# Per-half matmul groups issued as one operation, and one square activation per row block, in a four-layer convolution and recurrence trunk

## The chip, the cores and the metric

The kernel runs on one Trainium2 chip. The program is one launch on its eight cores; each core takes one of the eight batch elements, and the cores exchange nothing. The metric is the device time of the slowest core in microseconds (us), lower is better.

## The reference

The input is (8, 2048, 1024) in float32. Four residual layers follow each other, even, odd, even, odd, and a last normalization:

```python
for layer in range(4):
    h = h + mixer(rmsnorm(h, g), ...)     # even_mixer or odd_mixer
return rmsnorm(h, final_norm)
# rmsnorm: x * rsqrt(mean(x*x over the 1024 features) + 1e-6) * g
```

The even mixer projects 1024 features to 5 x 1024. One group goes through sigmoid gating, a causal depthwise convolution of 31 taps, a layer norm and two SiLU; the other is a causal running mean over 2, 4, 8 or 16 positions minus the value, a grouped 256 x 256 product and a SiLU gate. Both together are projected from 2048 back to 1024. The odd mixer projects to 2 x 1536, runs a causal convolution of 4 taps, two gates `r` and `i` (a 128 x 128 product per head, 12 heads, and a sigmoid), the scan h[t] = a[t] h[t-1] + b[t] with a = exp(-8 r softplus(-lambda)), a SiLU gate, and a projection from 1536 to 1024.

## The kernel before

The residual `H` stays in SBUF for the whole program: features on 128 partitions in 8 blocks (`kc`), 2048 positions along the free dimension, float32. Each layer is worked in two halves of 1024 positions (`hh`). A half is a list of steps. An even half has 8 pooling steps, 8 convolution steps (a1), 8 gate steps (a2) and 8 output steps (`mo`); an odd half has 12 head steps (`m`) and 8 output steps. A step has a weight load by DMA (three buffers `WS`), a `head`, sometimes a `tail`, and `deferred` parts that run one or two steps later. The loop at the end of `build_program` writes them out: head, then norm, then the pending `deferred` of the step before, then tail, then `deferred2` of two steps before. Nothing reorders this list: each engine executes its own part of it in this order.

Synchronization is by hand in the class `Prog`. `P.op` (L75) takes the function that issues instructions, the keys it reads and the keys it writes. It puts the waits ahead of the first instruction of that function, and one semaphore increment on the last one. So a consumer waits for the end of the whole operation, never for one instruction inside it. PSUM has eight banks of 512 float32, used as four pairs in rotation (`pspair`); the keys are ("ps", bank).

A result of 1024 positions needs two banks. `mm` (L245) and `mm_part` (L254) issue the accumulation group of one bank, so nearly every product is two operations, n = 0 and n = 1, with the same reads. Every consumer on ScalarE (`act`, L270) and VectorE reads both banks at once, `psw(p)` with the keys `pk(p)`.

Two places differ in structure from that. The first is `rms_stats` (L364), which stands at the start of each normalization. It squares the 8 blocks of `H` on ScalarE into `SQR` and sums over partitions with a matmul against a matrix of 1/1024 (`onesR`), accumulating in one pair of banks. `SQR` is one buffer of 1024 columns whose halves have keys of their own:

```python
act(SQR[:, tl(n)], H[...], AF.Square, [("H", kc, hh)], [("SQ", n)])      # n = 0, then n = 1
e.matmul(psb(p, n), onesR[:], SQR[:, tl(n)], start=(kc == 0), stop=(kc == KC - 1))
```

Then come Ln and Exp on ScalarE, and eight VectorE operations that write `HN` (L284). `rms_stats` runs ten times: at the very start, seven times inside the output steps (the norm of the next half stands in the queues behind the head of `mo` = 0, field `ofirst`), and twice at the end for the final norm. They are called stages 0 to 9 here, in order of time. Their matmuls are at L371 in the profile.

The second is the pair of gate products in the odd `deferred`: `pr` and `pi` for r and i, in the order pr bank 0, pi bank 0, pr bank 1, pi bank 1, four operations of one matmul each. ScalarE then takes tanh of `pr` (`TR`), tanh of `pi` (`TI`), two exponentials, a Relu and a square root with a table load on each side of it; VectorE multiplies (`TI`), writes `TX` and `XCB` of the next head (`tail`), scans (L650), gates `Y`, and copies the next `XR` (L288), for which TensorE's convolution matmuls of the tail wait. The gate matmuls read `XCB` (tile `UB` in the profile).

Of the kernel before, what the change touches and what calls it, by code (L numbers as in the profile page):

```python
# [167 lines left out]
def build_program(layers, do_final_norm):  # L168
# [13 lines left out]
    with ExitStack() as st:  # L182
# [63 lines left out]
        def mm(p, n, pairs, reads):  # L246
# [117 lines left out]
        def rms_stats(hh):  # L364
            p = pspair()
            for kc in range(KC):
                for n in range(2):
                    act(SQR[:, tl(n)], H[:, kc, hh * TH + n * NT:hh * TH + (n + 1) * NT], AF.Square, [("H", kc, hh)], [("SQ", n)])
                for n in range(2):
                    def fn(e, kc=kc, n=n):  # L370
                        return e.matmul(psb(p, n), onesR[:], SQR[:, tl(n)], start=(kc == 0), stop=(kc == KC - 1))  # L371
                    P.op("pe", fn, reads=["onesR", ("SQ", n)], writes=[("ps", 2 * p + n)])
            t, tk = tmpw()
            act(t, psw(p), AF.Ln, pk(p) + ["DERe"], [tk], bias=dc(112))
            act(ST[:, 2, :], t, AF.Exp, [tk], ["RS"], scale=-0.5)
# [5 lines left out]
                    ALU.mult, ALU.mult, [("H", kc, hh), "RS", "cvec"], [("HN", kc)])  # L381

        def inproj(p, slot, c0):
            for n in range(2):
                mm(p, n, [(WS[slot][:, c0 + kc * 128:c0 + (kc + 1) * 128], HN[:, kc, tl(n)]) for kc in range(KC)],
                   [("W", slot)] + [("HN", kc) for kc in range(KC)])

        steps = []

        def even_half(j, hh):  # L390
# [7 lines left out]
            for g in range(4):  # L398
                w = POOL_WINDOWS[g]
                gp = g % 2  # L400
                for hf in range(2):
# [45 lines left out]
                    def deferred(slot, buf, g=g, gp=gp):  # L447
                        for e_ in range(2):
                            pp = pspair()
                            for n in range(2):  # L450
                                mm(pp, n, [(WS[slot][:, 2048 + h2 * 256 + e_ * 128:2048 + h2 * 256 + (e_ + 1) * 128],
                                            Dv(h2)[:, tl(n)]) for h2 in range(2)],
                                   [("W", slot), ("Dp", 0), ("Dp", 1)])
# [8 lines left out]
            for ca in range(8):  # L462
# [30 lines left out]
                def tail(slot, buf, ca=ca):  # L493
                    ub = UB[buf]
                    pc = pspair()
                    ubk = [("UB", buf, "pad"), ("UB", buf, "d")]
                    for n in range(2):
                        mm(pc, n, [(DG[buf][:, k - DVE_TAPS, :], ub[:, 2 + n * NT + k:2 + n * NT + k + NT])
                                   for k in range(DVE_TAPS, CONV_K)], [("DG", buf)] + ubk)
# [55 lines left out]
            for mo in range(8):  # L555
                def dma(slot, mo=mo):
                    load_w(slot, [(0, 2048, woe[j, mo])])

                def head(slot, buf, mo=mo):
                    if mo == 0:  # L560
                        P.fence(("REG", "E"))
                    po = pspair()
                    obox[mo] = po
                    for n in range(2):
                        pairs = [(WS[slot][:, (8 + kc) * 128:(9 + kc) * 128], YBv(kc)[:, tl(n)]) for kc in range(8)]
                        pairs += [(WS[slot][:, kc * 128:(kc + 1) * 128], YAv(kc)[:, tl(n)]) for kc in range(6)]
                        mm_part(po, n, pairs, [("W", slot)] + [("YA", kc) for kc in range(6)] + [("YB", kc) for kc in range(8)],
                                first=True, last=False)

                def deferred2(slot, buf, mo=mo):  # L570
                    po = obox[mo]
                    for n in range(2):
                        pairs = [(WS[slot][:, kc * 128:(kc + 1) * 128], YAv(kc)[:, tl(n)]) for kc in (6, 7)]
                        mm_part(po, n, pairs, [("W", slot), ("YA", 6), ("YA", 7)], first=False, last=True)
                    hs = H[:, mo, hh * TH:(hh + 1) * TH]
                    tt("dve", hs, psw(po), hs, ALU.add, pk(po) + [("H", mo, hh)], [("H", mo, hh)])
                steps.append(dict(dma=dma, head=head, deferred=deferred2, flush=(mo == 0), ofirst=(mo == 0)))

        def odd_half(j, hh):
# [7 lines left out]
            for m in range(NHEAD):  # L587
# [30 lines left out]
                def tail(slot, buf, m=m):  # L618
                    xr = XRv(buf)
                    pc = pspair()  # L620
                    for n in range(2):
                        mm(pc, n, [(DG[buf][:, k, :], xr[:, 5 + n * NT + k:5 + n * NT + k + NT]) for k in range(4)],
                           [("DG", buf), ("XR", buf, "pad"), ("XR", buf, "d")])
                    ts("dve", TXv(buf), psw(pc), cv(ob + O_CCB + m), None, ALU.add, None, pk(pc) + ["cvec"], [("TX", buf)])
                    ts("dve", XCBv(buf), psw(pc), cv(ob + O_CCB + m), None, ALU.add, None, pk(pc) + ["cvec"], [("XCB", buf)])

                def deferred(slot, buf, m=m):
                    TR, TRk = TMP[:, 0, :], ("TMP", 0)
                    ti = 1 if buf == 0 else 3
                    TI, TIk = TMP[:, ti, :], ("TMP", ti)  # L630
                    TE, TEk = TMP[:, 2, :], ("TMP", 2)
                    pr, pi = pspair(), pspair()
                    for n in range(2):
# [25 lines left out]
            for mo in range(8):  # L659
# [3 lines left out]
                def head(slot, buf, mo=mo):  # L663
                    if mo == 0:
                        P.fence(("REG", "E"))
                    po = pspair()
                    oobox[mo] = po
                    for n in range(2):
                        mm_part(po, n, [(WS[slot][:, kc * 128:(kc + 1) * 128], Yv(kc)[:, tl(n)]) for kc in range(NHEAD - 2)],
                                [("W", slot)] + [("Y", kc) for kc in range(NHEAD - 2)], first=True, last=False)  # L670

                def deferred2(slot, buf, mo=mo):
                    po = oobox[mo]
                    for n in range(2):
                        mm_part(po, n, [(WS[slot][:, kc * 128:(kc + 1) * 128], Yv(kc)[:, tl(n)]) for kc in (NHEAD - 2, NHEAD - 1)],
                                [("W", slot), ("Y", NHEAD - 2), ("Y", NHEAD - 1)], first=False, last=True)
# [164 lines left out]
```

How the kernel before makes its waits and increments, by code:

```python
        def emit(e, wl=wl, fn=fn, sh=sh, inc=inc, n=n):  # L101
            for (h, v) in wl:
                e.wait_ge(h, v)
            r = fn(e)
            if isinstance(r, (list, tuple)):
                assert len(r) == n
                for x in r:
                    x.then_inc(sh, inc)
            else:
                assert n == 1
                r.then_inc(sh, inc)
# [21 lines left out]
        def emit(e, wl=wl):  # L133
            for (h, v) in wl:
                e.wait_ge(h, v)
```

## Time and profile before

| | us |
|---|---|
| runs of the kernel before, median of 2 | 2391.1 (2387.8 and 2394.4) |
| the profiled execution, its own time | 2384.98 |
| span of its slowest core, first to last instruction | 2383.4 |
| spans of the eight cores | 2367.1 to 2383.4 |
| TensorE matmuls busy in that span | 1978.6 |
| VectorE, ScalarE, GpSimd busy | 1478.1, 1105.0, 291.0 |

The profile is of core 5, the slowest. L-numbers are lines of the kernel before; where a helper issues an operation the line is the helper's (L251: the matmul in `mm`, L260: the one in `mm_part`, L270: every activation, L273: `tt`, L277: `ts`, L284: `stt`, L288: copies). "A <- B" in a list of waits says that A's engine sat idle until B was done.

### The profile page before, as it was taken

What the parts mean: (1) busy time and instruction counts of PE and PEld (TensorE: products, weight loads), DVE (VectorE), ACT (ScalarE), POOL (GpSimd) and SP (SyncE); (2) the same over time, 40 slices, a digit from 0 to 9 for tenths busy, and PEclk for the clock granted to TensorE, in tenths of its full rate; (3) what the DMA queues carried; (4) which work ended last, traced back from release to release, by engine and by line L of the source; (5) the groups of instructions that cost most, each with busy time, mean ns of one, the idle gap of its engine ahead of it and who ended that gap; (6) DMA issues with size and microseconds to landing.
All of it is one profiled execution on the core that took longest, in us unless ns stands there. A gap on an engine that the chain in (4) does not pass through costs nothing.

```text
span 2383.4 us, 24167 instructions; the slowest of 8 cores (2367.1 to 2383.4 us)
## 1 busy us (share of the span) xinstructions
PE 1978.6 (83%) x8256; PEld 848.5 (36%) x8256; DVE 1478.1 (62%) x1274; ACT 1105.0 (46%) x1659; POOL 291.0 (12%) x483
## 2 busy tenths in 40 slices
PE   1989889999898778877899989999989877787774
PEld 0434334444343333333344433444434332333231
DVE  2577762777735775577548776367773477547743
ACT  2364251544324774477435425055432467436733
POOL 0111001200002110221021100120000211022200
PEclk9999989999989888988899999999998988798885
DMA  7321034411323222422252113532122322132224
GB/s 177 51 45 27 14 54 80 66 27 27 48 48 56 46 34 34 62 45 34 34 83 39 28 22 49 84 59 35 27 45 44 59 41 40 31 62 41 37 47 141
DMA packets 58520, 120.50 MB, mean 51 GB/s; under 512 B 5024, under 2 KB 13216, under 8 KB 58400
## 3 DMA queue, kind: packets, MB, share of 16 engines
q0 software_dynamic: 53504, 101.73, 27.1%
q1 hardware_dynamic: 4896, 17.23, 2.4%
q8 instruction: 68, 1.11, 0.2%
q14 instruction: 52, 0.43, 0.1%
HBM read 212.26 MB, written 8.39 MB: 93 GB/s over the span
## 4 chain that ended last, share of the span: by engine, by line
PE 54%; DVE 18%; ACT 13%; issue 10%; DMA 4%; SPq 0%; DVEq 0%; ACTq 0%; POOL 0%; POOLq 0%
PE psall L251 36%; PE psall L260 14%; ACT TMP L270 7%; PE psall L371 3%; DVE R L650 2%; DVE TMP L273 2%; ACT L270 2%; DVE R L273 2%; DVE TMP L284 2%; ACT DG L360 2%; DVE DG L277 2%; DVE HN L284 1%; ACT SQR L270 1%; DVE UB L277 1%; DVE UB L273 1%
## 5 line engine op out<-in xcount | busy, mean ns | idle before, releaser
L251 PE MATMUL psall<-HN,WS 128*128 128x512 bf16 x4096 | 913.6, 383 | 17.2 <-DVE HN L284 12.3
L251 PEld LDWEIGHTS psall<-HN,WS 128*128 128x128 bf16 x4096 | 404.2, 99 | 518.6 <-issue 50.2
L260 PE MATMUL psall<-R,WS 128*128 128x512 bf16 x1792 | 422.6, 399 | 38.4 <-ACT TMP L270 18.9
L251 PE MATMUL psall<-UB,DG 128*128 128x512 bf16 x1472 | 326.5, 381 | 44.5 <-DVE UB L273 44.5
L284 DVE SCALAR_TENSOR_TENSOR TMP<-UB,cvec_s,TMP 128x1024 f32<-128x1024 bf16 x224 | 287.7, 1284 | 24.2 <-DVE TMP L277 0.5
L270 ACT ACTIVATE R<-psall 128x1024 f32<-128x1024 f32 x112 | 114.4, 1022 | 372.1 <-PE psall L251 359.1
L260 PEld LDWEIGHTS psall<-R,WS 128*128 128x128 bf16 x1792 | 180.3, 102 | 281.0 <-issue 96.1
L270 ACT ACT_TABLE_LOAD x125 | 160.4, 1283 | 255.4 <-PE psall L251 198.3
L251 PE MATMUL psall<-DG 128*128 128x512 bf16 x384 | 128.7, 496 | 129.4 <-DVE DG L288 120.7
L251 PEld LDWEIGHTS psall<-UB,DG 128*128 128x128 bf16 x1472 | 141.7, 97 | 229.9 <-issue 63.3
L360 ACT ACTIVATE DG<-ident,cvec_s 128x128 bf16<-128x128 bf16 x736 | 219.2, 390 | 0.0
L273 DVE TENSOR_TENSOR H<-psall,H 128x1024 f32<-128x1024 f32 x64 | 77.3, 1222 | 212.4 <-PE psall L260 212.4
L270 ACT ACTIVATE TMP<-psall 128x1024 f32<-128x1024 f32 x64 | 65.3, 1020 | 261.2 <-PE psall L251 242.1
L273 DVE TENSOR_TENSOR R<-R 128x1024 bf16<-128x1024 f32 (+4 forms) x128 | 157.5, 1231 | 45.6 <-ACT R L270 37.1
L270 ACT ACTIVATE TMP<-psall,DER 128x1024 f32<-128x1024 f32 x106 | 115.0, 1114 | 140.4 <-PE psall L251 137.4
L284 DVE SCALAR_TENSOR_TENSOR HN<-H,cvec_s,ST 128x1024 bf16<-128x1024 f32 x64 | 77.2, 1279 | 139.9 <-ACT ST L270 139.9
L273 DVE TENSOR_TENSOR TMP<-TMP 128x1024 f32<-128x1024 f32 x48 | 58.8, 1226 | 157.1 <-ACT TMP L270 157.1
L371 PE MATMUL psall<-SQR,onesR 128*128 128x512 f32 x160 | 98.0, 649 | 65.8 <-ACT SQR L270 62.2
L270 ACT ACTIVATE SQR<-H 128x512 fp32r<-128x512 f32 x160 | 94.9, 626 | 108.2 <-PE psall L371 77.0
L270 ACT ACTIVATE TMP<-TMP,DER 128x1024 f32<-128x1024 f32 x100 | 118.7, 1187 | 0.0
L251 PEld LDWEIGHTS psall<-DG 128*128 128x128 bf16 x384 | 42.1, 118 | 209.8 <-issue 193.0
L273 DVE TENSOR_TENSOR UB<-psall,TMP 128x1024 bf16<-128x1024 f32 x32 | 39.2, 1225 | 95.6 <-ACT DG L360 75.5
(72 smaller groups left out, 1553.1 us busy)
## 6 DMA issues: line engine op xcount, KB each, us to landing
WS<-wie POOLq DMA_DIRECT2D x64, 512.0 KB, 5.8
WS<-wio POOLq DMA_DIRECT2D x48, 512.0 KB, 5.4
WS<-woe POOLq DMA_DIRECT2D x32, 512.0 KB, 5.6
WS<-woo POOLq DMA_DIRECT2D x32, 384.0 KB, 4.5
H<-xin SPq DMA_DIRECT2D x16, 512.0 KB, 25.8
WS<-wie POOLq DMA_DIRECT2D x32, 256.0 KB, 3.7
out<-ST SPq DMA_DIRECT2D x16, 512.0 KB, 3.3
WS<-wgt POOLq DMA_DIRECT2D x48, 64.0 KB, 5.3
```

Of the source, the lines that this page charges most:

```text
L251: r = e.matmul(psb(p, n), l, rh, start=(i == 0), stop=(i == k - 1))
L260: r = e.matmul(psb(p, n), l, rh, start=(first and i == 0), stop=(last and i == k - 1))
L270: P.op("act", lambda e: e.activation(out=out, in_=in_, func=func, **kw), reads=reads, writes=writes)
L273: P.op(eng, lambda e: e.tensor_tensor(out=out, in0=in0, in1=in1, op=op), reads=reads, writes=writes)
L277: P.op(eng, lambda e: e.tensor_scalar(out=out, in0=in0, scalar1=s1, scalar2=None, op0=op0), reads=reads, writes=writes)
L284: P.op("dve", lambda e: e.scalar_tensor_tensor(out=out, in0=in0, scalar=scalar, in1=in1, op0=op0, op1=op1), reads=reads, writes=writes)
L360: return [e.activation(out=DG[buf][:, k, :], in_=ident[:], func=AF.Identity, scale=cvec[:, col0 + k:col0 + k + 1]) for k in range(ntap)]
L371: return e.matmul(psb(p, n), onesR[:], SQR[:, tl(n)], start=(kc == 0), stop=(kc == KC - 1))
L650: P.op("dve", lambda e: e.tensor_tensor_scan(out=HSv, data0=Av(buf), data1=TI, initial=init, op0=ALU.mult, op1=ALU.add), reads=[("A", buf) ...
```

## The change

A new helper `mm2` issues both banks of a pair as one operation, and all former callers of `mm` and `mm_part` use it. The matmuls come in the same order, but the first bank no longer has an increment of its own. In `rms_stats` one activation squares all 1024 columns of a block, and the two matmuls behind it are one operation; `SQR` has a single key. The four gate matmuls of a head are one operation, in the order pr bank 0, pr bank 1, pi bank 0, pi bank 1.

```diff
+        def mm2(p, pairs_of, reads, first=True, last=True):
+            def fn(e):
+                r = None
+                for n in range(2):
+                    pairs = pairs_of(n)
+                    k = len(pairs)
+                    for i, (l, rh) in enumerate(pairs):
+                        r = e.matmul(psb(p, n), l, rh, start=(first and i == 0), stop=(last and i == k - 1))
+                return r
+            P.op("pe", fn, reads=reads, writes=[("ps", 2 * p), ("ps", 2 * p + 1)])
...
         def rms_stats(hh):
             p = pspair()
             for kc in range(KC):
-                for n in range(2):
-                    act(SQR[:, tl(n)], H[:, kc, hh * TH + n * NT:hh * TH + (n + 1) * NT], AF.Square, [("H", kc, hh)], [("SQ", n)])
-                for n in range(2):
-                    def fn(e, kc=kc, n=n):
-                        return e.matmul(psb(p, n), onesR[:], SQR[:, tl(n)], start=(kc == 0), stop=(kc == KC - 1))
-                    P.op("pe", fn, reads=["onesR", ("SQ", n)], writes=[("ps", 2 * p + n)])
+                act(SQR[:, :], H[:, kc, hh * TH:(hh + 1) * TH], AF.Square, [("H", kc, hh)], [("SQ",)])
+
+                def fn(e, kc=kc):
+                    r = None
+                    for n in range(2):
+                        r = e.matmul(psb(p, n), onesR[:], SQR[:, tl(n)], start=(kc == 0), stop=(kc == KC - 1))
+                    return r
+                P.op("pe", fn, reads=["onesR", ("SQ",)], writes=pk(p))
...
         def inproj(p, slot, c0):
-            for n in range(2):
-                mm(p, n, [(WS[slot][:, c0 + kc * 128:c0 + (kc + 1) * 128], HN[:, kc, tl(n)]) for kc in range(KC)],
-                   [("W", slot)] + [("HN", kc) for kc in range(KC)])
+            mm2(p, lambda n: [(WS[slot][:, c0 + kc * 128:c0 + (kc + 1) * 128], HN[:, kc, tl(n)]) for kc in range(KC)],
+                [("W", slot)] + [("HN", kc) for kc in range(KC)])
...
                     pr, pi = pspair(), pspair()
-                    for n in range(2):
-                        mm(pr, n, [(WS[slot][:, 2048:2176], XCBv(buf)[:, tl(n)])], [("W", slot), ("XCB", buf)])
-                        mm(pi, n, [(WS[slot][:, 2176:2304], XCBv(buf)[:, tl(n)])], [("W", slot), ("XCB", buf)])
+                    def gates(e):
+                        r = None
+                        for (pq, c0) in ((pr, 2048), (pi, 2176)):
+                            for n in range(2):
+                                r = e.matmul(psb(pq, n), WS[slot][:, c0:c0 + 128], XCBv(buf)[:, tl(n)], start=True, stop=True)
+                        return r
+                    P.op("pe", gates, reads=[("W", slot), ("XCB", buf)], writes=pk(pr) + pk(pi))
```

The pooling product, the two convolutions and the four output-projection groups are rewritten like `inproj`.

What stands in a row on each engine moves in two places. On TensorE at the start of the program, in the first `rms_stats` and the first input projection, there stood:

```order
L142 UNCONDITIONAL_BRANCH [waits barrier_Pool_Activation_PE_DVE_SP_release]
L371 MATMUL psall<-SQR,onesR 128x512 [waits s_dve,s_act]
L371 MATMUL psall<-SQR,onesR 128x512 [waits s_act] x15
L251 MATMUL psall<-HN,WS 128x512 [waits d_w0,s_dve]
L251 MATMUL psall<-HN,WS 128x512 x31
```

and now:

```order
L383 MATMUL psall<-SQR,onesR 128x512 [waits s_dve,s_act]
L383 MATMUL psall<-SQR,onesR 128x512
L383 MATMUL psall<-SQR,onesR 128x512 [waits s_act]
L383 MATMUL psall<-SQR,onesR 128x512
L383 MATMUL psall<-SQR,onesR 128x512 [waits s_act]
```

Only every second matmul waits for ScalarE, and what it waits for is the square of both halves. On ScalarE at the same place (`DER` holds constants, `SQR` the squares, `TMP` and `ST` are the Ln and the Exp) there stood:

```order
L270 ACTIVATE DER<-cvec_s 128x12 [waits d_c]
L270 ACTIVATE DER<-cvec_s 128x12
L270 ACTIVATE SQR<-H 128x512 [waits d_x]
L270 ACTIVATE SQR<-H 128x512
L270 ACTIVATE SQR<-H 128x512 [waits s_act,s_pe] x14
L270 ACTIVATE TMP<-psall,DER 128x1024 [waits s_pe,s_pool]
L270 ACTIVATE ST<-TMP 128x1024 [waits s_act]
```

and now:

```order
L281 ACTIVATE DER<-cvec_s 128x12 [waits d_c]
L281 ACTIVATE DER<-cvec_s 128x12
L281 ACTIVATE SQR<-H 128x1024 [waits d_x]
L281 ACTIVATE SQR<-H 128x1024 [waits s_act,s_pe] x7
L281 ACTIVATE TMP<-psall,DER 128x1024 [waits s_pe,s_pool]
L281 ACTIVATE ST<-TMP 128x1024 [waits s_act]
```

Sixteen activations have become eight, and the wait of the second to the eighth is for both matmuls of the block before. The other place is the odd head step on ScalarE; the two rows TMP<-psall,DER are the tanh of `pr` and of `pi`. There stood:

```order
L270 ACTIVATE R<-psall 128x1024 [waits s_pe]
L270 ACTIVATE TMP<-psall,DER 128x1024 [waits s_pe]
L270 ACTIVATE TMP<-psall,DER 128x1024 [waits s_pe,s_dve]
L270 ACTIVATE TMP<-TMP,DER 128x1024 [waits s_act]
L270 ACTIVATE R<-TMP,DER 128x1024
```

and now:

```order
L281 ACTIVATE R<-psall 128x1024 [waits s_pe]
L281 ACTIVATE TMP<-psall,DER 128x1024 [waits s_pe]
L281 ACTIVATE TMP<-psall,DER 128x1024 [waits s_dve]
L281 ACTIVATE TMP<-TMP,DER 128x1024 [waits s_act]
L281 ACTIVATE R<-TMP,DER 128x1024
```

The second tanh no longer waits for TensorE, because the first one already waits for the single increment behind all four matmuls. The order of VectorE, GpSimd and SyncE is the same in both kernels.

## Rows read from the trace of the kernel before

**Rows 1.** The page: busy time by engine, share of the span, instructions.
```profile
PE 1978.6 (83%) x8256; PEld 848.5 (36%) x8256; DVE 1478.1 (62%) x1274; ACT 1105.0 (46%) x1659; POOL 291.0 (12%) x483
```

**Rows 2.** The page: the chain that ended last, by engine.
```profile
PE 54%; DVE 18%; ACT 13%; issue 10%; DMA 4%; SPq 0%; DVEq 0%; ACTq 0%; POOL 0%; POOLq 0%
```

**Rows 3.** Waits of TensorE over the span: us in total, times, longest us.
```profile
PE psall L251 <- DVE DG L288: 120.7, 43, 4.8
...
PE psall L260 <- DVE H L273: 8.6, 3, 3.0
```

**Rows 4.** The chain in stage 0: start us, us, what.
```profile
41.51 0.64 ACT SQR L270
...
42.28 0.78 PE psall L371
43.14 0.64 ACT SQR L270
...
48.83 1.31 PE psall L371 x2
50.28 1.12 ACT TMP L270
```

**Rows 5.** TensorE by time, stages 1 and 7: start us, us, what, idle before.
```profile
333.29 0.82 PE L371 MATMUL psall<-SQR,onesR 128*128 128x512 f32 x2
334.75 0.99 PE L371 MATMUL psall<-SQR,onesR 128*128 128x512 f32 x2 [0.64 <-ACT SQR L270]
336.10 0.99 PE L371 MATMUL psall<-SQR,onesR 128*128 128x512 f32 x2 [0.36 <-ACT SQR L270]
...
2045.86 0.99 PE L371 MATMUL psall<-SQR,onesR 128*128 128x512 f32 x2 [0.57 <-ACT SQR L270]
```

**Rows 6.** L371 in stages 3 and 8: ns min/median/max, first and last start.
```profile
L371 PE MATMUL psall<-SQR,onesR x16: 465/763/767, 909.3 to 920.7; 128*128 128x512 f32 x16
L371 PE MATMUL psall<-SQR,onesR x16: 396/531/767, 2327.7 to 2338.6; 128*128 128x512 f32 x16
```

**Rows 7.** Groups, squares 512 and 1024 wide: busy us, mean ns, idle before.
```profile
L270 ACT ACTIVATE SQR<-H 128x512 fp32r<-128x512 f32 x160 | 94.9, 626 | 108.2 <-PE psall L371 77.0 <-DMA H<-xin 30.2 <-ACT SQR L270 0.2
L270 ACT ACTIVATE TMP<-R 128x1024 f32<-128x1024 f32 x32 | 33.6, 1051 | 68.3 <-DVE R L284 68.3
```

**Rows 8.** Stretches: length, busy PE, PEld, DVE, ACT, POOL, PEclk, DMA share, GB/s.
```profile
338.00:345.00 7.00, 5.61 (x10) 2.52 (x9) 0.00 (x0) 4.62 (x8) 0.00 (x0) 0.50 0.00 1
1480.00:1530.00 50.00, 48.91 (x216) 21.28 (x215) 16.92 (x14) 3.11 (x3) 3.35 (x6) 0.96 0.36 59
```

**Rows 9.** ScalarE by time at the end, stage 9.
```profile
2342.89 1.14 ACT L270 ACTIVATE SQR<-H 128x512 fp32r<-128x512 f32 x2
...
2356.78 1.12 ACT L270 ACTIVATE TMP<-psall,DER 128x1024 f32<-128x1024 f32 x1 [1.00 <-PE psall L371]
2362.42 1.06 ACT L270 ACTIVATE ST<-TMP 128x1024 f32<-128x1024 f32 x1 [4.52 <-DVE ST L284]
```

**Rows 10.** One odd head step, TensorE and ScalarE by time.
```profile
769.37 1.03 PE L251 MATMUL psall<-UB,WS 128*128 128x512 bf16 x4
...
770.28 2.12 ACT L270 ACTIVATE TMP<-psall,DER 128x1024 f32<-128x1024 f32 x2 [3.08 <-PE psall L251]
...
777.47 7.07 PE L251 MATMUL psall<-HN,WS 128*128 128x512 bf16 x32
```

**Rows 11.** The chain in the next head step, one piece.
```profile
774.16 11.04 PE psall L251 x43
```

**Rows 12.** The last gate group of an odd half, TensorE and ScalarE by time.
```profile
2274.53 1.87 PE L251 MATMUL psall<-UB,WS 128*128 128x512 bf16 x4 [3.38 <-DVE UB L277]
...
2276.06 2.12 ACT L270 ACTIVATE TMP<-psall,DER 128x1024 f32<-128x1024 f32 x2 [3.88 <-PE psall L251]
```

**Rows 13.** TensorE by time: the first group after stage 0, and a convolution group.
```profile
62.45 7.78 PE L251 MATMUL psall<-HN,WS 128*128 128x512 bf16 x24 [12.32 <-DVE HN L284]
...
565.30 10.11 PE L251 MATMUL psall<-UB,DG 128*128 128x512 bf16 x46 [1.55 <-DVE UB L273]
```

More of the change, by code:

```diff
@@ L449, in deferred @@
                             pp = pspair()
-                            for n in range(2):
-                                mm(pp, n, [(WS[slot][:, 2048 + h2 * 256 + e_ * 128:2048 + h2 * 256 + (e_ + 1) * 128],
-                                            Dv(h2)[:, tl(n)]) for h2 in range(2)],
-                                   [("W", slot), ("Dp", 0), ("Dp", 1)])
+                            mm2(pp, lambda n, e_=e_: [(WS[slot][:, 2048 + h2 * 256 + e_ * 128:2048 + h2 * 256 + (e_ + 1) * 128],
+                                                       Dv(h2)[:, tl(n)]) for h2 in range(2)],
+                                [("W", slot), ("Dp", 0), ("Dp", 1)])
                             t, tk = tmpw()
@@ L496, in tail @@
                     ubk = [("UB", buf, "pad"), ("UB", buf, "d")]
-                    for n in range(2):
-                        mm(pc, n, [(DG[buf][:, k - DVE_TAPS, :], ub[:, 2 + n * NT + k:2 + n * NT + k + NT])
-                                   for k in range(DVE_TAPS, CONV_K)], [("DG", buf)] + ubk)
+                    mm2(pc, lambda n: [(DG[buf][:, k - DVE_TAPS, :], ub[:, 2 + n * NT + k:2 + n * NT + k + NT])
+                                       for k in range(DVE_TAPS, CONV_K)], [("DG", buf)] + ubk)
                     acc, acck = tmpw()
@@ L563, in head @@
                     obox[mo] = po
[L564 to L568, printed above, removed]
+                    mm2(po, lambda n: [(WS[slot][:, (8 + kc) * 128:(9 + kc) * 128], YBv(kc)[:, tl(n)]) for kc in range(8)]
+                        + [(WS[slot][:, kc * 128:(kc + 1) * 128], YAv(kc)[:, tl(n)]) for kc in range(6)],
+                        [("W", slot)] + [("YA", kc) for kc in range(6)] + [("YB", kc) for kc in range(8)], first=True, last=False)
                 def deferred2(slot, buf, mo=mo):
                     po = obox[mo]
-                    for n in range(2):
-                        pairs = [(WS[slot][:, kc * 128:(kc + 1) * 128], YAv(kc)[:, tl(n)]) for kc in (6, 7)]
-                        mm_part(po, n, pairs, [("W", slot), ("YA", 6), ("YA", 7)], first=False, last=True)
+                    mm2(po, lambda n: [(WS[slot][:, kc * 128:(kc + 1) * 128], YAv(kc)[:, tl(n)]) for kc in (6, 7)],
+                        [("W", slot), ("YA", 6), ("YA", 7)], first=False, last=True)
                     hs = H[:, mo, hh * TH:(hh + 1) * TH]
@@ L620, in tail @@
                     pc = pspair()
-                    for n in range(2):
-                        mm(pc, n, [(DG[buf][:, k, :], xr[:, 5 + n * NT + k:5 + n * NT + k + NT]) for k in range(4)],
-                           [("DG", buf), ("XR", buf, "pad"), ("XR", buf, "d")])
+                    mm2(pc, lambda n: [(DG[buf][:, k, :], xr[:, 5 + n * NT + k:5 + n * NT + k + NT]) for k in range(4)],
+                        [("DG", buf), ("XR", buf, "pad"), ("XR", buf, "d")])
                     ts("dve", TXv(buf), psw(pc), cv(ob + O_CCB + m), None, ALU.add, None, pk(pc) + ["cvec"], [("TX", buf)])
@@ L632, in deferred @@
                     pr, pi = pspair(), pspair()
-                    for n in range(2):
-                        mm(pr, n, [(WS[slot][:, 2048:2176], XCBv(buf)[:, tl(n)])], [("W", slot), ("XCB", buf)])
-                        mm(pi, n, [(WS[slot][:, 2176:2304], XCBv(buf)[:, tl(n)])], [("W", slot), ("XCB", buf)])
+                    def gates(e):
[5 more added lines that the diff above has]
+                    P.op("pe", gates, reads=[("W", slot), ("XCB", buf)], writes=pk(pr) + pk(pi))
                     act(TR, psw(pr), AF.Tanh, pk(pr) + ["DERhb"], [TRk], scale=0.5, bias=dc(128 + 12 * j + m))
@@ L667, in head @@
                     oobox[mo] = po
-                    for n in range(2):
-                        mm_part(po, n, [(WS[slot][:, kc * 128:(kc + 1) * 128], Yv(kc)[:, tl(n)]) for kc in range(NHEAD - 2)],
-                                [("W", slot)] + [("Y", kc) for kc in range(NHEAD - 2)], first=True, last=False)
+                    mm2(po, lambda n: [(WS[slot][:, kc * 128:(kc + 1) * 128], Yv(kc)[:, tl(n)]) for kc in range(NHEAD - 2)],
+                        [("W", slot)] + [("Y", kc) for kc in range(NHEAD - 2)], first=True, last=False)
                 def deferred2(slot, buf, mo=mo):
                     po = oobox[mo]
-                    for n in range(2):
-                        mm_part(po, n, [(WS[slot][:, kc * 128:(kc + 1) * 128], Yv(kc)[:, tl(n)]) for kc in (NHEAD - 2, NHEAD - 1)],
-                                [("W", slot), ("Y", NHEAD - 2), ("Y", NHEAD - 1)], first=False, last=True)
+                    mm2(po, lambda n: [(WS[slot][:, kc * 128:(kc + 1) * 128], Yv(kc)[:, tl(n)]) for kc in (NHEAD - 2, NHEAD - 1)],
+                        [("W", slot), ("Y", NHEAD - 2), ("Y", NHEAD - 1)], first=False, last=True)
                     hs = H[:, mo, hh * TH:(hh + 1) * TH]
```

## The prediction

> **What bounds the kernel now.** I read the busy shares first, then the chain that ended last, then the list of TensorE's waits, and then the three places that the change touches, in order of time. TensorE is busy 83% of the span, no other engine over 62% [rows 1], and it holds 54% of the last chain, three times VectorE's share [rows 2]. So a microsecond added to TensorE's own row mostly reaches the end. Its waits show where that is not so: 120.7 us go to the odd head steps, where the convolution waits for VectorE's copy of `XR`; in the output steps the largest kind is 8.6 us [rows 3]. The even steps and the output steps are TensorE's; the odd head steps are a ring through TensorE, ScalarE and VectorE.
>
> The third view is `rms_stats` itself. In stage 0 the chain goes to and fro: square, matmul, square [rows 4]. The buffer `SQR` is the link. The square of half 0 of the next block waits only for the matmul of half 0, so the square of half 1 and the matmul of half 1 lie beside others. A block takes 43.14 - 41.51 = 1.63 us there, and 336.10 - 334.75 = 1.35 us in a stretch where the matmuls are quicker [rows 4, 5]. TensorE's later rows stand behind these sixteen matmuls, so the seven stages inside output steps hold up TensorE for their whole length.
>
> **The change part by part.**
>
> *The helper for both banks.* It takes away increments, and no wait: both halves had the same reads, and every consumer waits for both banks anyway. Does an increment cost TensorE anything? A group of 46 matmuls with one inner half boundary takes 10.11 us [rows 13], one of 32 with three inner boundaries 7.07 us [rows 10]. With a last matmul of 0.38 us, and p per matmul and b per boundary, 45p + b = 9.73 and 31p + 3b = 6.69; that gives p = 0.216 and b = 0, and rounding leaves b under 0.01 us. I take 0. Some 720 increments go, so the most that this part can give is 7 us, and it can hardly cost anything.
>
> The Trainium skill (TensorE: Matmul & The Clock Gate, section on the per-tile semaphore tail) says that matmuls which each increment a semaphore serialize these increments at 26.3 ns each, and that one on the last suffices. By that, 720 fewer would be an estimated 18.9 us saved, and the sum below would be 48 instead of 67. The page measured many small packed tiles; in these rows, with 216 ns between increments at the least, the boundary shows nothing.
>
> *The fused square.* The cost is the lost overlap. Nothing now lies beside anything: one square of 1024 columns, both matmuls, then the next square, which waits for the second of them. For the square I take 1.05 us from the other 1024-wide squares of this kernel; the two 512-wide ones took 626 ns each and, started one behind the other, 1.14 us [rows 7, 9]. These are the ends, 1.05 to 1.14. From a square's end to the matmul is 0.14 us, from a matmul's end to the next square 0.08 us [rows 4]. Two matmuls that wait for nothing between take 0.82 us at the full clock [rows 5] and 1.31 us at the half clock [rows 4]. So a block takes
>
> - full clock: 1.05 + 0.14 + 0.82 + 0.09 = 2.10 us, was 1.35
> - half clock: 1.05 + 0.14 + 1.31 + 0.08 = 2.58 us, was 1.63
>
> Stages 1 to 7 begin at the full clock and lose it: in stage 1 the last 7 us stand at 0.50 [rows 8]. Before, between 4 and 7 us of each stage passed at the full clock, so I give the new loop 2.5 of its 7 periods at 2.10 and 4.5 at 2.58, and then 0.55 to the start of the last matmul: 5.25 + 11.61 + 0.55 = 17.4 us from the first start to the last. Before these were 10.9 to 11.4 us [rows 6] (both ends), 11.1 in the mean. The bounds are all full, 15.1 us, and all half, 18.6 us.
>
> - Stage 0 is at the half clock: 7 x (2.58 - 1.63) + 0.4 for the longer first square = **7.0**. Nothing else runs then.
> - Stages 1 to 7: 7 x (17.4 - 11.1) = **44.1**.
> - In stages 3, 4 and 7 TensorE waits for the first square [rows 5] (the row of 2045.86), now 0.43 us longer: 3 x 0.43 = **1.3**. In the other four the first square is long done.
> - Stage 8: 17.4 - 10.9 = **6.5**.
> - Stage 9 runs while VectorE still writes stage 8's results through the output DMA. It took 2356.78 - 2342.89 = 13.9 us from the first square to Ln, and will take 1.05 + 0.14 + 7 x 2.58 + 1.31 + 0.15 = 20.7, 6.8 more. Its Exp could have begun at 2356.78 + 1.12 = 2357.9 and began at 2362.4, behind VectorE [rows 9]: that covers 4.5, which leaves **2.3**. The cover is then gone, and the Exp is late next.
>
> Together 61.2 us. In the seven inner stages what follows is output projection: 48.91 of 50 us busy after stage 5 [rows 8]. There is no wait in it that the delay could fill, save the 3 us for `H` in three places [rows 3], and this one hangs on the same Exp and moves along. VectorE and ScalarE are idle enough there; `HN` is needed some 40 us later.
>
> *The gates.* `TR`'s tanh waited for pr bank 1, the third matmul of four, and now waits for the fourth. It began 0.91 us after the first matmul, while the four took 1.03 [rows 10]. The price is one matmul, 0.216 us at the full clock, and 0.43 at the half clock, as in the last group of each odd half, 1.87 us long [rows 12]. It counts where the ring runs through the gates: a piece of 43 is 8 convolution, 32 projection and 3 gate matmuls [rows 11]. From 720 to 905 us the chain has four pieces of 43 and one of 3, and with the last group six passes per half out of twelve: 4 x (5 x 0.216 + 0.43) = **6.0**. Bounds: 0, and all 48 passes, 11.3. That a single matmul of the four now comes earlier for `pi` helps nobody, since `TI` runs behind `TR`.
>
> Sum: 61.2 + 6.0 = 67.2 us. On the profiled execution's 2385.0 this is 2452.2; that execution lies 6.1 us below the median shown, so I predict 2391.1 + 67.2 = **2458 us**, 2.8% slower.
>
> **The rivals.**
> 1. *The low clock spreads.* TensorE's share of the stage falls from 1.29 us in 1.63 to 1.31 in 2.58, and the half clock comes at once: 18.6 us for each of stages 1 to 8, 8 x 1.2 = 9.6 us more. It may then stay longer in the projection behind. After the 12 us of idleness at stage 0, 24 matmuls took 7.78 us where 24 at 0.216 and a longer last one make 5.3 [rows 13]: 2.5 us at the most for each stage, against some 1.5 lost there now. With 1 us more in seven stages, 2475 us. For it: the stage already loses the clock. Against: it comes back within a dozen matmuls even from idleness.
> 2. *The full clock holds through the stage.* Then 7 x 2.10 + 0.42 = 15.1, 4.0 more than before in each inner stage instead of 6.3, and 4.2 in stage 8: 67.2 - 16.1 - 2.3 = 48.8, so 2440 us. Against it: the clock fell with TensorE busier than it will be.
> 3. *The increments did cost something* that the two rows hide by rounding: 7 us back, 2451 us. The Trainium skill's figure above would make it 2439.
> 4. *Not slower.* The delay of the inner stages is absorbed because the odd head steps are a ring, not TensorE's row: the 120.7 us of waits would take up what stages 1 to 7 add, and only stage 0, the end and the gates are paid, 7.0 + 8.8 + 6.0 = 21.8, 2413 us. It decides from the point where over 19 of the 67 us are taken up, 2.8 us in each of seven stages. Against it: these waits come from a ring that cannot start before TensorE's projection is done, so they move as a whole, and each inner stage is followed by some 40 us of projection first.
>
> **How the numbers follow.** A change within 2% is about what a measurement of this kernel can't tell from none; 2% is 47.8 us, at 2438.9. Chances: the forecast 0.60, rival 1 0.17, rival 2 0.10, rival 3 0.05, rival 4 0.06, anything else 0.02. Slower by over 2%: the forecast, rivals 1 and 3 and half of rival 2, 0.87. Within 2%: the other half, rival 4 and most of the rest, 0.12. Faster by over 2%: 0.01. The range leaves out rival 4 and what lies beyond rival 1. Below, it takes in rival 2 with gates that cost nothing, 2434, and a little more; above, all 48 gate passes and the longer square (0.09 x 80 = 7 us) on top of the forecast or part of it on rival 1: 2428 to 2480.
>
> **What would show it.** Right: squares of about 1.05 us, 80 of them; a block every 2.1 to 2.6 us and 17 us from the first to the last L371 start of a stage; the first tanh about 1.13 us after the first gate matmul; unchanged 7.07 us for 32 projection matmuls; TensorE's waits for the squares up by some 60 us. Wrong: a stage under 15 us, projection groups that have become shorter, or waits of TensorE behind the stages that shrink by what the stages gain.

## The result and the profile after

| | before | after |
|---|---|---|
| median of the runs, us | 2387.5 (10 runs) | 2456.6 (13 runs) |
| profiled execution, us | 2384.98 | 2447.14 |
| span of its slowest core, us | 2383.4 | 2445.6 |
| mean of the spans of eight cores, us | 2376.7 | 2438.6 |

The kernel is slower by 2.6%: the ratio of after to before is 1.0261, with a 95% interval of 1.0240 to 1.0282. Disturbed runs, in which the cores of one die ran slower, are left out of the ratio, though not out of the medians, which without them are 2387.1 and 2448.4 us. The prediction was 2458 us, 67 us more than before; the means of the eight spans differ by 61.9 us. So it is luck that the table's 2456.6 stands so near the 2458.

The page of the kernel after, busy time by engine and the chain that ended last, answers to [rows 1, 2]:

```profile
PE 1952.5 (80%) x8093; PEld 842.7 (34%) x8256; DVE 1477.0 (60%) x1274; ACT 1089.7 (45%) x1579; POOL 290.8 (12%) x483
...
PE 54%; ACT 17%; DVE 15%; issue 10%; DMA 4%; SPq 0%; DVEq 0%; ACTq 0%; POOL 0%; POOLq 0%
```

TensorE has the same 8256 weight loads; some matmul records are missing, which is why its busy time reads less. ScalarE has 80 instructions fewer and 15 us less to do, and the program takes 62 us longer. What has changed is where the work stands in the chain: ScalarE's share of it is up from 13% to 17%. The waits of TensorE, which answer to [rows 3]:

```profile
PE psall L383 <- ACT SQR L281: 138.3, 75, 37.8
PE psall L262 <- DVE DG L299: 107.9, 39, 5.2
...
PE psall L643 <- DVE UB L288: 58.7, 26, 3.8
...
PE psall L262 <- DVE H L284: 9.0, 3, 3.3
```

The wait for the squares was 62.2 us and is 138.3, 76 us more (L383 is what was L371). The wait for `H` in the output steps has stayed, 8.6 then and 9.0 now. Stage 1 on TensorE and on ScalarE, in order of time, answers to [rows 5]:

```profile
339.25 0.82 PE L383 MATMUL psall<-SQR,onesR 128*128 128x512 f32 x2
341.36 0.70 PE L383 MATMUL psall<-SQR,onesR 128*128 128x512 f32 x2 [1.30 <-ACT SQR L281]
343.36 1.19 PE L383 MATMUL psall<-SQR,onesR 128*128 128x512 f32 x2 [1.30 <-ACT SQR L281]
345.85 1.19 PE L383 MATMUL psall<-SQR,onesR 128*128 128x512 f32 x2 [1.30 <-ACT SQR L281]
```
```profile
342.16 1.06 ACT L281 ACTIVATE SQR<-H 128x1024 fp32r<-128x1024 f32 x1 [0.94 <-PE psall L383]
344.65 1.06 ACT L281 ACTIVATE SQR<-H 128x1024 fp32r<-128x1024 f32 x1 [1.43 <-PE psall L383]
347.14 1.06 ACT L281 ACTIVATE SQR<-H 128x1024 fp32r<-128x1024 f32 x1 [1.43 <-PE psall L383]
```

Each engine stands still while the other works: TensorE for 1.30 us per block, ScalarE for 0.94 or 1.43 us. A block takes 343.36 - 341.36 = 2.00 us at the full clock and 345.85 - 343.36 = 2.49 us at the half clock, where it took 1.35 and 1.63. From 345 to 357 us the granted clock was 0.50. The same chase as a chain, in the form of [rows 4]:

```profile
342.16 1.06 ACT SQR L281
343.22 0.14 issue
343.36 1.21 PE psall L383 x2
...
344.65 1.06 ACT SQR L281
```

Here 0.14 + 1.21 + 0.08 us lie between two squares, and nothing lies beside them. The stage from its first to its last matmul start, which answers to [rows 6]:

```profile
L383 PE MATMUL psall<-SQR,onesR x16: 397/628/767, 926.9 to 943.9; 128*128 128x512 f32 x16
L383 PE MATMUL psall<-SQR,onesR x16: 390/628/767, 2380.8 to 2397.9; 128*128 128x512 f32 x16
```

Stages 3 and 8 took 17.0 and 17.1 us, were 11.4 and 10.9. The slowest core is another one than before (5 before, 4 now), and the cores of one run differ by 13 to 16 us, so the sums that follow are read in all eight cores of each profiled execution. The starts of the norm's 160 weight loads cut each core's span into ten stages and the stretches between them, and the table has means over the cores, in us.

| kernel | the ten stages | odd stretches (4) | even stretches (4) | after stage 9 | span |
|---|---|---|---|---|---|
| before | 112.6 | 973.1 | 1222.4 | 25.9 | 2376.7 |
| after | 166.6 | 985.6 | 1219.3 | 23.3 | 2438.6 |

The odd stretches run between stages 2 and 3, 3 and 4, 6 and 7, 7 and 8, the even ones between the others up to stage 8. What is missing to the span is the 38 us before stage 0 and the 5 to 6 us between stages 8 and 9. Over all the runs the standard error is 0.5 to 1.5 us for the odd stretches and 1.2 to 2.6 for the even ones. The stages are 54.0 us longer, the odd stretches 12.5, the end 2.5 shorter.

### The profile page after: what moved, and what is told of

It reads as the page before. It is cut to its first block, busy times and chain, and to the rows that moved or that the text cites. A ratio compares the mean times of both kernels' runs of the same rounds, so it can differ in the third digit from the quotient of the medians.

```text
span 2445.6 us, 23656 instructions; the slowest of 8 cores (2432.6 to 2445.6 us)
## 1 busy us (share of the span) xinstructions
PE 1952.5 (80%) x8093; PEld 842.7 (34%) x8256; DVE 1477.0 (60%) x1274; ACT 1089.7 (45%) x1579; POOL 290.8 (12%) x483
## 3 DMA queue, kind: packets, MB, share of 16 engines
q0 software_dynamic: 53504, 101.73, 25.9%
## 4 chain that ended last, share of the span: by engine, by line
PE 54%; ACT 17%; DVE 15%; issue 10%; DMA 4%; SPq 0%; DVEq 0%; ACTq 0%; POOL 0%; POOLq 0%
PE psall L262 48%; ACT TMP L281 8%; PE psall L383 4%; ACT SQR L281 3%; DVE TMP L284 2%; ACT L281 2%; ACT DG L371 2%; PE psall L643 2%; DVE R L284 2%; DVE TMP L295 1%; DVE DG L288 1%; DVE HN L295 1%; DVE UB L288 1%; DVE UB L284 1%; DMA H<-xin 1%
## 5 line engine op out<-in xcount | busy, mean ns | idle before, releaser
L262 PE MATMUL psall<-R,WS 128*128 128x512 bf16 x1880 | 450.2, 399 | 53.0 <-ACT TMP L281 20.2
L262 PEld LDWEIGHTS psall<-R,WS 128*128 128x128 bf16 x1920 | 192.4, 102 | 310.6 <-issue 113.1
L371 ACT ACTIVATE DG<-ident,cvec_s 128x128 bf16<-128x128 bf16 x736 | 218.0, 389 | 0.0
L383 PE MATMUL psall<-SQR,onesR 128*128 128x512 f32 x160 | 86.5, 637 | 138.3 <-ACT SQR L281 138.3
L281 ACT ACTIVATE SQR<-H 128x1024 fp32r<-128x1024 f32 x80 | 84.3, 1054 | 170.4 <-PE psall L383 140.2
L643 PE MATMUL psall<-UB,WS 128*128 128x512 bf16 x192 | 54.9, 413 | 58.7 <-DVE UB L288 58.7
```

Of the source, the lines that this page charges most:

```text
L281: P.op("act", lambda e: e.activation(out=out, in_=in_, func=func, **kw), reads=reads, writes=writes)
L371: return [e.activation(out=DG[buf][:, k, :], in_=ident[:], func=AF.Identity, scale=cvec[:, col0 + k:col0 + k + 1]) for k in range(ntap)]
L383: r = e.matmul(psb(p, n), onesR[:], SQR[:, tl(n)], start=(kc == 0), stop=(kc == KC - 1))
L643: r = e.matmul(psb(pq, n), WS[slot][:, c0:c0 + 128], XCBv(buf)[:, tl(n)], start=True, stop=True)
```

## The experiments

Four kernels first take the change apart. All times of one group of runs are against the kernel before on the same chip.

**Only the helper.** Squares, norm matmuls and gates as before; the rest as after:

```diff
-                act(SQR[:, :], H[:, kc, hh * TH:(hh + 1) * TH], AF.Square, [("H", kc, hh)], [("SQ",)])
+                for n in range(2):
+                    act(SQR[:, tl(n)], H[:, kc, hh * TH + n * NT:...], AF.Square, [("H", kc, hh)], [("SQ", n)])
...
-                    P.op("pe", gates, reads=[("W", slot), ("XCB", buf)], writes=pk(pr) + pk(pi))
+                    for n in range(2):
+                        mm(pr, n, [(WS[slot][:, 2048:2176], XCBv(buf)[:, tl(n)])], [("W", slot), ("XCB", buf)])
+                        mm(pi, n, [(WS[slot][:, 2176:2304], XCBv(buf)[:, tl(n)])], [("W", slot), ("XCB", buf)])
```

> The kernel after with the norm's squares and matmuls and the four gate operations put back as before, so only the projection, convolution, pooling and output groups are issued as one operation per pair of banks. My theory: increments inside a pair cost TensorE nothing, so the time is that of before, 2387 us, within 4 us; 32 projection matmuls still take 7.07 us. Rival (each removed increment is worth about 26 ns, some 500 of them): 13 us faster, 2374 us. If part of the change's cost came from the helper it would be over 2392 us.

Measured: 2388.1 us, ratio 0.9989 (0.9966 to 1.0012). A projection group and a convolution group on TensorE, in order of time:

```profile
561.54 10.11 PE L262 MATMUL psall<-UB,DG 128*128 128x512 bf16 x46 [1.55 <-DVE UB L284]
571.49 7.07 PE L262 MATMUL psall<-HN,WS 128*128 128x512 bf16 x32
```

These are the 10.11 and 7.07 us of [rows 13, 10], to the last digit, with one increment less in the first and two less in the second. The run has 496 increments fewer; the expected saving of 13 us would be a ratio of 0.9945, outside the interval. The interval alone would leave room for 8 us. The mean span of the eight cores, over the 9 and 18 executions behind the ratio, is closer: 2375.9 against 2376.3 us, a difference with a standard error of 1.0. The increments cost nothing that can be measured, and the per-tile semaphore tail that the Trainium skill gives (TensorE: Matmul & The Clock Gate, section on the per-tile semaphore tail) doesn't carry over to matmuls of 216 ns.

**Helper and gates, norm as before.**

```diff
-                act(SQR[:, :], H[:, kc, hh * TH:(hh + 1) * TH], AF.Square, [("H", kc, hh)], [("SQ",)])
+                for n in range(2):
+                    act(SQR[:, tl(n)], H[:, kc, hh * TH + n * NT:...], AF.Square, [("H", kc, hh)], [("SQ", n)])
...
```

> The kernel after with only the norm's squares and matmuls put back as before; the gates are one operation. My prediction's term for the gates, six passes of the chain per odd half: 6 us slower than before, 2393 us. Rival, from the profile after, in which the four odd stretches together are 12.5 us longer: every one of the 48 gate groups is paid, 11 to 13 us slower, 2399 us, and the first tanh begins 1.12 us after the first gate matmul against 0.91 before in every head. Second rival, the odd stretches grew for another reason (the clock after the longer stages): then 0, 2387 us. Against the kernel after it is 55 to 61 us faster in all cases.

Measured: 2396.5 us, ratio 1.0039 (1.0015 to 1.0063), so 4 to 15 us slower. The stages are back at 112.3 us, the odd stretches are 984.2 us, 11.1 more than before: 6.2 in the steps from one head's gates to the next, 2.1 from the last gates to the next stage, and 2.7 from a stage to the first gates. Gate matmuls and tanh, in order of time:

```profile
775.08 1.03 PE L641 MATMUL psall<-UB,WS 128*128 128x512 bf16 x4
...
776.20 2.12 ACT L281 ACTIVATE TMP<-psall,DER 128x1024 f32<-128x1024 f32 x2 [3.24 <-PE psall L641]
```

The tanh begins 1.12 us after the first gate matmul, 0.21 later than in [rows 10], as the fourth matmul would have it. The rival in which the odd stretches grew because of the longer stages falls: here the stages are short.

**Helper and norm, gates as before.**

```diff
-                    P.op("pe", gates, reads=[("W", slot), ("XCB", buf)], writes=pk(pr) + pk(pi))
+                    for n in range(2):
+                        mm(pr, n, ...)
+                        mm(pi, n, ...)
```

> The kernel after with only the gates put back as before; the squares are 1024 wide and the norm's matmuls one operation per block. My theory: the ten norm stages are 54 us longer inside, of which some 3 us are covered at the end, so 51 to 57 us slower than before, 2438 to 2444 us, and 6 to 13 us faster than the kernel after. Stage lengths 16.2 to 17.6 us as in the profile after; the odd stretches are back at their old length. Rival, the odd stretches grew because of the clock after the longer stages: then this takes as long as the kernel after, 2449 to 2456 us.

Measured: 2445.3 us, ratio 1.0231 (1.0179 to 1.0283). Stages 167.3 us, odd stretches 977.1, 4.0 more than before. Of these, 1.3 is the longer first square of stages 3, 4 and 7: from the last gates of a half to the stage it takes 11.98 us in each of the three, 11.55 or 11.56 before. Another 2.7 lies between a stage and the first gates. That stretch is just as much longer in the run before this one, where the stages are short, and only 1.4 us longer in the kernel after, which has both. So it belongs neither to the gates nor to the stages, and its cause is open. The ratio makes the norm worth 55 us, with an interval of 43 to 68; the means of the spans say 57.6 of the 61.9 us. The gates are the smaller part.

**The gates as two pairs**, norm as before:

```diff
+                    mm2(pr, lambda n: [(WS[slot][:, 2048:2176], XCBv(buf)[:, tl(n)])], [("W", slot), ("XCB", buf)])
+                    mm2(pi, lambda n: [(WS[slot][:, 2176:2304], XCBv(buf)[:, tl(n)])], [("W", slot), ("XCB", buf)])
-                    P.op("pe", gates, reads=[("W", slot), ("XCB", buf)], writes=pk(pr) + pk(pi))
```

> As the kernel with the norm put back as before, but the gates are two operations of two matmuls, first both banks of pr, then both banks of pi. The first tanh then waits for the second matmul instead of the third (before) or the fourth (after). If every gate group is on the ring, it begins 0.22 us earlier than before in each of 48 heads (0.43 in the last of each half): 11 us faster than before, 2376 us, and 22 us faster than the one-operation gates. If only six of twelve count: 6 us faster, 2381 us. Rival, the second tanh is late then instead, since it waits for the fourth matmul as before: no gain, 2387 us.

Measured: 2379.0 us, ratio 0.9958 (0.9933 to 0.9984): faster than before by 4 to 16 us. The odd stretches are 966.1 us, 7.0 less than before and 18.1 less than with one operation. Two heads in order of time:

```profile
761.96 1.02 PE L262 MATMUL psall<-UB,WS 128*128 128x512 bf16 x4 [0.85 <-DVE UB L288]
779.26 1.03 PE L262 MATMUL psall<-UB,WS 128*128 128x512 bf16 x4
```
```profile
762.65 1.11 ACT L281 ACTIVATE TMP<-psall,DER 128x1024 f32<-128x1024 f32 x1 [2.23 <-PE psall L262]
764.00 1.11 ACT L281 ACTIVATE TMP<-psall,DER 128x1024 f32<-128x1024 f32 x1 [0.23 <-DVE R L653]
...
779.96 2.12 ACT L281 ACTIVATE TMP<-psall,DER 128x1024 f32<-128x1024 f32 x2 [2.81 <-PE psall L262]
```

The first tanh begins 0.69 us after the first gate matmul. In the first of these heads the second tanh then waits 0.23 us for the scan, which still reads the buffer that it writes. The step from one head's gates to the next shows which heads pay. These are means over cores and halves, in us, for the eleven steps of a half:

| kernel | steps 1 to 11 | sum of 4 halves |
|---|---|---|
| before | 12.92 13.16 16.22 13.03 16.41 12.92 16.10 12.91 16.53 12.91 12.77 | 623.5 |
| one operation (this group) | 13.14 13.24 16.18 13.20 16.81 13.14 16.27 13.14 16.24 13.13 12.94 | 629.7 |
| two pairs | 12.71 12.77 16.26 12.81 16.13 12.76 16.38 12.69 16.23 12.69 12.77 | 616.8 |

The short steps 1, 2, 4, 6, 8 and 10 move by about one matmul, up with one operation and down with the pairs. Step 11 moves up only, and the four long ones scatter. Why they differ shows in the first Exp, which ScalarE runs behind both tanhs. The table has its start counted from the first weight load of the gates, means over cores and halves, in us, and what the delays against before come to over all 48 groups:

| kernel | groups 1, 2, 4, 6, 8, 10 | groups 3, 5, 7, 9, 11 | group 12 | sum of the delays |
|---|---|---|---|---|
| before | 3.14 | 3.11 | 3.58 | |
| one operation (this group) | 3.35 | 3.20 | 4.00 | 8.6 |
| kernel after | 3.39 | 3.24 | 4.00 | 10.4 |
| two pairs | 2.89 | 3.09 | 3.22 | -7.7 |

In groups 3, 5, 7, 9 and 11 the scan holds the second tanh: it begins about 2.1 us after the gates' first weight load both before and with the pairs. There the pairs gain almost nothing, and one operation costs 0.09 us instead of 0.21, since the second tanh was late already. The way the gates are issued also moves TensorE's clock: in these steps it stood at the half clock for 165 us before, for 178 with one operation and for 154 with the pairs (sum of four halves, mean over the cores). What that costs was not separated.

Then four kernels for the loop of the norm. **The wide square alone**, with the norm's matmuls as two operations; the activation now writes both keys:

```diff
-                P.op("pe", fn, reads=["onesR", ("SQ",)], writes=pk(p))
+                    P.op("pe", fn, reads=["onesR", ("SQ", n)], writes=[("ps", 2 * p + n)])
```

> The kernel after, but the two norm matmuls of a block are two operations again, each half of the squares with its own key; the square stays 1024 wide. My theory: the next square writes both halves and so waits for both matmuls in any case, so the ten stages are as long as after, 166 us together against 113 before (first to last matmul start). Rival (it is the merged matmul operation that holds up the loop): back near 113 us, since each matmul releases its own half.

**The merged matmuls alone**, with two squares of 512:

```diff
-                act(SQR[:, :], H[:, kc, hh * TH:(hh + 1) * TH], AF.Square, [("H", kc, hh)], [("SQ",)])
+                for n in range(2):
+                    act(SQR[:, tl(n)], H[:, kc, hh * TH + n * NT:...], AF.Square, [("H", kc, hh)], [("SQ", n)])
...
-                P.op("pe", fn, reads=["onesR", ("SQ",)], writes=pk(p))
+                P.op("pe", fn, reads=["onesR", ("SQ", 0), ("SQ", 1)], writes=pk(p))
```

> The kernel after, but the square is two activations of 512 columns again, and the two norm matmuls stay one operation that waits for both. My theory: either merge alone cuts the overlap. Both squares take 1.14 us instead of 1.05, so a block takes 0.09 us more than after: the ten stages 172 us together. Rival (it is the wide square that holds up the loop): back near 113 us.

Measured, one execution each: the ten stages 166.6 us with the wide square alone, 174.0 us with the merged matmuls alone; the times 2453.5 and 2457.7 us. Each merge by itself breaks the overlap, and undoing only one of them gains nothing. At the half clock the blocks of the second take 2.58 us, TensorE in order of time, stage 8:

```profile
2397.33 1.19 PE L384 MATMUL psall<-SQR,onesR 128*128 128x512 f32 x2 [1.39 <-ACT SQR L281]
2399.91 1.19 PE L384 MATMUL psall<-SQR,onesR 128*128 128x512 f32 x2 [1.39 <-ACT SQR L281]
```

TensorE waits 1.39 us there and 1.30 with the wide square, and the ten stages differ by 7.4 us over 80 blocks. So the fused square itself is worth 0.09 us a block, as expected: it is the quicker instruction, and costs by what it makes wait.

**One and two buffers.** A second float32 buffer of 4096 bytes per partition did not fit beside the other tensors, so the squares and the matrix are in bfloat16 in both of these, and only the number of buffers differs between them:

```diff
-        SQR = sb("SQR", [128, TH], F32R)
+        SQR = sb("SQR", [128, 2 * TH], BF16)
...
+                b0 = (kc % 2) * TH
+                act(SQR[:, b0:b0 + TH], H[:, kc, hh * TH:(hh + 1) * TH], AF.Square, [("H", kc, hh)], [("SQ", b0)])
...
+                P.op("pe", fn, reads=["onesR", ("SQ", b0)], writes=pk(p))
```

> The kernel after with the squares and the matrix of 1/1024 in bfloat16 (the squares are rounded to bfloat16 before the sum), one buffer. It is the reference run for the next one: the loop stays square, two matmuls, square, and only the matmuls get shorter, from 0.42 and 0.56 us per matmul to 0.216 and 0.43. A block 1.05 + 0.14 + 0.6 + 0.1 = 1.9 us at the full clock, 2.2 at the half: the ten stages about 145 to 150 us together, 2434 us, slower than before by some 2%.

> As the run before it, but with two buffers of bfloat16 squares in turn, which take the room of the one float32 buffer. Nothing else differs. My theory: the one buffer is the link, so now the squares run back to back at the pitch of 1024-wide activations, 0.96 to 1.0 us, and the matmuls beside them: the ten stages 70 to 80 us together, shorter than before's 113, and the time 2356 to 2366 us, faster than before although the slower gates are still in. Rival (the round trip between the engines costs, not the buffer): no change against the one-buffer run, 2434 us.

Measured: one buffer, ratio 1.0236 (1.0205 to 1.0266), 2444.9 us in the profiled execution, stages 153.7 us. Two buffers, 2361.5 us, ratio 0.9891 (0.9862 to 0.9920), stages 70.7 us. The one-buffer run came out somewhat slower than expected (blocks of 1.89 and 2.31 us, where I had 1.9 and 2.2), the other within its range. TensorE and ScalarE in stage 1 of the two-buffer run, in order of time:

```profile
333.62 0.59 PE L384 MATMUL psall<-SQR,onesR 128*128 128x512 bf16 x2 [0.35 <-ACT SQR L281]
334.56 0.59 PE L384 MATMUL psall<-SQR,onesR 128*128 128x512 bf16 x2 [0.35 <-ACT SQR L281]
```
```profile
330.52 5.79 ACT L281 ACTIVATE SQR<-H 128x1024 bf16<-128x1024 f32 x6 [1.10 <-PE psall L384]
```

Six squares run without a gap, one every 0.95 us, and the matmuls fit beside them. The same instructions with one buffer chase each other. That is the direct evidence that the stage's length is set by the reuse of `SQR`, 83 us between one buffer and two. Not all of it reaches the end: the mean span is 76.5 us shorter. The stretch after stage 9 is 5.9 us longer, and TensorE waits 18.2 us for `H` in the output steps where it waited 6.8 with one buffer.

**Both improvements**, two buffers and the gates in pairs:

```diff
-                    P.op("pe", gates, reads=[("W", slot), ("XCB", buf)], writes=pk(pr) + pk(pi))
+                    mm2(pr, ...)
+                    mm2(pi, ...)
```

> The run with two bfloat16 buffers of squares, and the gates as two operations of two matmuls, both banks of pr first (squares rounded to bfloat16 before the sum, as there). If the two effects lie in different stretches and add: from 2361 us the one-operation gates' 9 to 11 us go, and the 7 to 10 us that the pairs gave against before come on top, 2341 to 2346 us, 0.980 to 0.983 of before; the ten stages stay at 71 us, the odd stretches at 966 us. Rival (the heads after a shorter stage wait for something else, so the gates' gain is not to be had twice): over 2352 us.

Measured: ratio 0.9836 (0.9806 to 0.9865), median 2348.3 us, 2343.7 in the profiled execution. Stages 70.3 us, odd stretches 971.5, 14.9 less than with the one-operation gates. The effects add, a little under what was expected for the gates. This version beats both kernels, with the squares rounded to bfloat16.

## Why the prediction was right

The direction, the size and the mechanism held: the whole-buffer operations took away the overlap in the norm, and the later increment delayed the gates. Two terms were mis-sized. By its own steps, in us, forecast beside the mean over the cores:

| step | forecast | measured |
|---|---|---|
| the helper | 0 | -0.5, standard error 1.0 (spans of the helper-only run; not in the sum) |
| stage 0 | 7.0 | 5.6, and 0.4 more before it |
| stages 1 to 7 | 44.1 | 37.6 |
| first square of stages 3, 4, 7 | 1.3 | 1.3 |
| stage 8 | 6.5 | 5.4 |
| stage 9, with the cover at the end | 2.3 | 3.5 |
| gates | 6.0 | 11.2 (the rest of the odd stretches) |
| even stretches | 0 | -3.1, standard error 2.3 |
| sum | 67.2 | 61.9 |

*The loop was sized 0.1 us too long per block.* I put 2.10 and 2.58 us; measured 2.00 and 2.49. The square was right, 1054 ns against 1.05, and so were the 0.14 and 0.08 us between the engines. The pair of matmuls was too dear: I took 0.82 and 1.31 us, and behind a wait it takes 0.70 and 1.19. The pair of 0.82 that I used had been issued behind other matmuls; that one is still 0.82 now, the first row of stage 1 above. The split of the seven periods between the clocks, 2.5 and 4.5, was near: in stages 1 to 7 of the core on the page two, or with stages 2, 5 and 6 three, periods stood below 2.2 us.

*The gates were sized too low.* What was wrong is the count of passes. I counted pieces of one core's chain in one half, and got six groups of twelve that pay in full and six that pay nothing. The table of the first Exp shows that all pay something: six some 0.21 us, five 0.09 and the last 0.42, together 8.6 us in the run with the gates alone. In the kernel after it is 10.4, because groups 2 and 3 often run at the half clock there; in core 4, for instance, the four matmuls took 1.76 us:

```profile
769.53 1.76 PE L643 MATMUL psall<-UB,WS 128*128 128x512 bf16 x4 [2.45 <-DVE UB L288]
```

The steps and the last stretch, without the longer first square, grew by 8.3 and 9.8 us, which fits. The other 1.4 of the 11.2 us lies between a stage and the first gates, in the stretch whose changes stay open. Both errors were of opposite sign, 9 us down in the norm and 5 us up in the gates, which is part of why the sum came so near.

*A row was misread.* The prediction calls 8.6 us the largest kind of TensorE's waits in the output steps. The same list has a larger one:

```profile
PE psall L260 <- ACT TMP L270: 18.9, 7, 3.5
```

Six of the seven end less than 10 us ahead of a stage and none stands right behind one; the one ahead of stage 1 ends at 324.73 us, and the stage begins at 333.29. The stretches between the stages gave nothing back, so the sum does not change.

*The rivals.* The low clock did not spread. For rival 1 every inner stage would have taken 18.6 us; they took 16.2 to 16.7, with the first two or three periods at the full clock, and in the 20 us behind stages 1 to 7 the half clock lasted 4.1 us, 3.7 before. Rival 2 did not come either, since the clock fell in every stage. Rival 3 and the Trainium skill's figure behind it were refused by the helper-only run: its 496 increments would have been 5 us of rival 3's 7, and 13 by the figure, against 0.5 with a standard error of 1.0. Rival 4, the delay of the inner stages absorbed in the odd heads, would have shown as odd stretches that shrink when the stages grow. They did not: with the norm changed and the gates as before they were 977.1 us against 973.1. The even stretches did not give anything back that stands out of the scatter either. Their -3.1 us appear in the helper-only execution as well, where no stage is longer, and its spans over all executions hold no such gain; so scatter is the likely cause, which is not shown.

*The cover at the end* was real but smaller. After stage 9 the kernel took 2.5 us less, and I had counted on 4.5; between stages 8 and 9 it took 0.7 us more.

## What to carry to other kernels

Before two halves of a loop are merged, look for what they share: here one buffer between two engines, and with whole-buffer operations each engine waits out the other. The wide square is 0.09 us quicker than the two narrow ones, and still the block became 0.65 to 0.86 us longer. With a second buffer, in bfloat16, the same wide square gave the shortest stages of all; narrow squares with two buffers were not tried. An operation that carries the only increment for several results should end where the first consumer's input ends. Fewer increments gained nothing here, so nothing is lost by one more behind the pair that is wanted first.

## What was not expected of the hardware

- Two float32 matmuls of 512 columns took 0.82 us issued right behind other matmuls at the full clock, and 0.70 us behind a wait (stage 1 above). The run with the wide square alone has the same two values.
- Activations of 1024 columns are recorded with 1.05 us and come every 0.95 us when nothing holds them (the six squares above); in the loop of the kernel after they cost the full 1.06 and the 0.14 us to the other engine.
- With two buffers stages 1, 2, 5, 6 and 8 kept the full clock in all cores, though TensorE was busy for 4.4 of 7 us, less than in the stages before the change that lost it (5.6 of 7 at the half clock, [rows 8]). Stages 3, 4 and 7 lost it for 1.3 to 3.2 us in the mean. This is stage 1:

```profile
330.00:337.00 7.00, 4.36 (x17) 1.15 (x16) 0.00 (x0) 5.79 (x6) 0.00 (x0) 1.00 0.00 0
```

The granted clock is the 1.00 near its end. The bfloat16 matmuls alone do not keep it: the run with one buffer has the same ones, and its inner stages stood at the half clock for 9 to 13 us each. Whether the shorter stage alone would keep it, with float32 matmuls, was not tried.
